# Output product of token tile pairs as seven block products in place of eight

**Trace summary.** One profiled execution on the slowest core, in us unless ns is written; L12 is line 12 of the kernel. 1 busy time (PEld: TensorE's weight loads), 2 busy tenths in 40 slices (PEclk: granted clock), 3 DMA queues, 4 the chain that ended last, 5 costly groups with the idle time before them and its releaser, 6 DMA issues.

```text
span 2039.3 us, 32609 instructions; the slowest of 8 cores (2036.9 to 2039.3 us)
## 1 busy us (share of the span) xinstructions
PE 1998.7 (98%) x10872; PEld 986.7 (48%) x10872; DVE 1091.2 (54%) x1600; ACT 578.3 (28%) x1122; POOL 365.2 (18%) x698
## 2 busy tenths in 40 slices
PE   6899999999999999999999999999999999999998
PEld 3445544444454554444454455444445455544443
DVE  4665555545565555554557555554554745555433
ACT  4431222223333122222233212222333321222211
POOL 4500011033320001103331001111333100110011
PEclk9999999999999999999999999999999999999999
DMA  8631344386432225519623214453761431353243
GB/s 226 113 65 32 68 67 64 57 181 190 115 63 54 43 58 83 75 39 217 184 76 68 59 32 84 63 77 67 215 187 37 78 67 32 52 75 50 83 145 134
DMA packets 132022, 187.35 MB, mean 92 GB/s; under 512 B 71442, under 2 KB 77202, under 8 KB 131860
## 3 DMA queue, kind: packets, MB, share of 16 engines
q0 software_dynamic: 41040, 71.39, 23.8%
q1 hardware_dynamic: 90820, 113.89, 18.7%
HBM read 198.79 MB, written 42.35 MB: 118 GB/s over the span
## 4 chain that ended last, share of the span: by engine, by line
PE 77%; DVE 8%; POOL 7%; issue 5%; ACT 2%; DMA 1%; ACTq 0%; DVEq 0%; POOLq 0%; SPq 0%
PE ps L462 62%; PE ps L794 7%; PE ps L541 6%; POOL sb_stats L455 5%; DVE sb_ar L441 3%; DVE sb_ar L437 3%; POOL sb_stats L453 1%; ACT sb_hbuf L433 1%; PE ps L701 1%; DMA sb_ring<-w_v 1%; PE ps L671 1%; ACT sb_ar L433 1%; DVE sb_ar L632 1%; DMA sb_wout<-x_in 0%; ACTq L200 0%
## 5 line engine op out<-in xcount | busy, mean ns | idle before, releaser
L462 PE MATMUL ps<-sb_hT,sb_ring 128*128 128x512 bf16 (+1 forms) x7040 | 1323.7, 347 | 1.2 <-DVE sb_mix L573 1.1
L462 PEld LDWEIGHTS ps<-sb_hT,sb_ring 128*128 128x128 bf16 x7040 | 627.2, 98 | 643.3 <-issue 1.4
L433 ACT ACTIVATE sb_ar<-ps 128x512 f32<-128x512 f32 (+3 forms) x576 | 356.9, 621 | 865.2 <-PE ps L462 544.4
L794 PE MATMUL ps<-sb_wout,sb_mix 128*128 128x512 bf16 x2176 | 470.3, 379 | 0.0
L794 PEld LDWEIGHTS ps<-sb_wout,sb_mix 128*128 128x128 bf16 x2176 | 212.9, 98 | 256.8
L389 POOL DMA_DIRECT2D sb_ring<-w_t x176 | 94.9, 542 | 977.2 <-PE ps L462 535.3
L437 DVE TENSOR_TENSOR sb_ar<-ps,sb_ar 128x512 f32<-128x512 f32 (+1 forms) x240 | 145.7, 607 | 158.1 <-PE ps L462 154.2
L541 PE MATMUL ps<-sb_ring,sb_hT 128*128 128x512 bf16 x1088 | 184.6, 331 | 13.4 <-DVE sb_mix L573 6.7
L441 DVE SCALAR_TENSOR_TENSOR sb_ar<-sb_pcx,sb_convw,sb_ar 128x512 f32<-128x512 f32 x192 | 144.3, 752 | 92.0 <-ACT sb_ar L767 81.6
L437 DVE TENSOR_TENSOR sb_pcx<-ps,sb_ar 128x512 f32<-128x512 f32 x96 | 66.4, 692 | 207.7 <-PE ps L462 207.7
L455 POOL TENSOR_TENSOR sb_stats<-sb_stats,sb_neghalf 128x1 f32<-128x1 f32 x204 | 163.5, 802 | 30.9 <-POOL sb_stats L453 1.1
(11 more groups left out here) (58 smaller groups left out, 539.6 us busy)
## 6 DMA issues: line engine op xcount, KB each, us to landing
sb_ring<-w_t POOLq DMA_DIRECT2D x176, 256.0 KB, 5.5
x_mid<-sb_ar SPq DMA_DIRECT2D x51, 512.0 KB, 3.3
sb_ar<-x_mid SPq DMA_DIRECT2D x51, 512.0 KB, 4.6
sb_wout<-w_out POOLq DMA_DIRECT2D x64, 256.0 KB, 9.5
sb_ar<-x_in SPq DMA_DIRECT2D x25, 512.0 KB, 5.4
y_o<-sb_ar SPq DMA_DIRECT2D x17, 512.0 KB, 3.0
sb_ring<-w_v POOLq DMA_DIRECT2D x32, 192.0 KB, 12.1
sb_wout<-x_in SPq DMA_DIRECT2D x9, 512.0 KB, 8.3
```

The costliest lines, as they stand in the source:

```text
L433: return emit(ACT, lambda a: a.activation(out=out, in_=in_, func=func, scale=scale, **kw), reads=reads, writes=writes)
L462: ins = pe.matmul(bank(b, n), lhsT=wa.ap[:, k, :], rhs=hT[:, k, c0:c0 + n], start=(k == 0), stop=(k == 7))
L794: ins = pe.matmul(bank(b + half), lhsT=mix[:, k, j * 128:(j + 1) * 128], rhs=wout[:, k, half * 512:(half + 1) * 512], start=(k == 0), stop ...
```

**Old kernel.**

| | before |
|---|---|
| median of 3 runs | 2041.59 us |
| the profiled execution's own time | 2040.35 us |
| its span on the slowest core | 2039.3 us |
| spans of the 8 cores | 2036.9 to 2039.3 us |
| granted TensorE clock | 0.997 to 0.998 of full |
| PE busy | 1998.7 us, 98% of the span |
| DVE, ACT, POOL busy | 54%, 28%, 18% |
| output product's matmuls (2176) | 470.3 us of PE |

**Computes.**

```python
h = rmsnorm(x, pre_g)
proj = h @ w_in                                   # 1024 -> u, v, z_a, p, z_b, xc, bg, cg, z_c
a_out, vn = chunk_gmlp(u, v, v_g, w_s, b_s)       # 6 heads x 128
b_out = pool_mixer(p, ...)                        # 4 groups x 128
c_out = short_conv(xc, bg, cg, ...)               # 6 heads x 128
mix = concat(a_out*silu(z_a), b_out*silu(z_b), c_out*silu(z_c))   # width 2048
out = mix @ w_out                                 # 2048 -> 1024
x = x + rmsnorm(out, post_g)
```

**Change tried.** Token tiles 0 to 15 go in pairs (t1, t2) = (2p, 2p+1), with tile 16 multiplied first as before. Blocks of the left side are the two tiles (rows) by the two halves of the 2048 mixing columns, A11, A12, A21, A22; the weights are split in the same way, B11 to B22, each 1024 by 512. Seven products of 8 matmuls each give the four output blocks. They need sums of weight blocks, formed once per layer (T3, T2, T1 in stage C, T4 after the product of tile 16, over B12), and sums of the tiles' blocks, four bf16 operations of 128x1024 per pair (`s_job`). Partial results are joined in PSUM, with three copies by ACT and two additions by DVE per pair. T3 and T1 lie in weight slots whose tiles have been used, T2 in the new `tex`; for its 8 KB a partition the scratch of the dynamic DMA is set to 8192. The norms of the two tiles of a pair are interleaved with the next pair's products, and the first four v products of the next layer follow the last pair. The v weights no longer pass the ring: they are loaded into the mixing columns of tiles 0 to 5 (column blocks 0 to 7) while pairs 5 and 6 are multiplied, and the ring takes weights of the next layer only from its v stage on.

```diff
-    nc = bass.Bass("TRN2", target_bir_lowering=False)
+    nc = bass.Bass("TRN2", target_bir_lowering=False, dynamic_dma_scratch_size=8192)
...
+        tex = sb("tex", [128, 8, 512], BF16)
...
-            if not pending:
+            if not pending or pending[0].lay > st["lay"]:
...
-            a.n, a.src = 6, w_v[l]
+            a.ap, a.kres = mix[:, 0:8, 0:WA], [Res() for _ in range(8)]
...
+        def load_wv(l, ks, ex=()):
+            wv = W[l]["v"]
+            for k in ks:
+                emit(POOL, lambda g: g.dma_start(out=mix[:, k, 0:WA], in_=w_v[l][:, k * WA:(k + 1) * WA]),
+                     writes=[wv.kres[k]], dsem=d_wv[k], extra=ex)
...
+                    load_x(l, NT - 1)
                     load_x(l, 0)
+                    slots_a = prev_slots
+                    slots_b = wz.slots + wc.slots + wx.slots + wb.slots
...
+                    if c == 5:
+                        if ci == 4:
+                            job = Out(l, slots_a, slots_b)
+                            job.t3()
+                        elif ci == 0:
+                            job.t2()
+                        elif ci == 1:
+                            job.s_job(0)
...
+            job.t1()
+            return job
...
-        def out_mm(j):
-            ci = min(j // 4, 4)
-            b = alloc_banks(2)
-
-            def f(pe):
-                for k in range(16):
-                    for half in range(2):
-                        ins = pe.matmul(bank(b + half), lhsT=mix[:, k, j * 128:(j + 1) * 128],
-                                        rhs=wout[:, k, half * 512:(half + 1) * 512],
-                                        start=(k == 0), stop=(k == 15))
-                return ins
-            emit(PE, f, reads=[R_mix[k][ci] for k in range(16)] + R_wout, writes=[bank_res[b], bank_res[b + 1]])
-            return b
-
...
+                self.B11, self.B12 = wout[:, 0:8, 0:512], wout[:, 0:8, 512:1024]
+                self.B21, self.B22 = wout[:, 8:16, 0:512], wout[:, 8:16, 512:1024]
+                self.T3, self.T1, self.T2 = four(slots_a), four(slots_b), tex[:]
...
+            def t3(self):
+                self.dve(self.T3, self.B22, self.B12, ALU.subtract, self.rlo + self.rhi, self.rT3)
+
+            def t2(self):
+                self.dve(self.T2, self.T3, self.B11, ALU.add, self.rT3 + self.rlo, self.rT2)
+
+            def t1(self):
+                self.dve(self.T1, self.B22, self.T2, ALU.subtract, self.rT2 + self.rhi, self.rT1)
+
+            def t4(self):
+                self.dve(self.B12, self.B21, self.T2, ALU.subtract, self.rT2 + self.rlo + self.rhi, self.rT4,
+                         extra=[self.plain_tok])
+
+            def blk(self, h, t):
+                return mix[:, 8 * h:8 * h + 8, t * 128:(t + 1) * 128]
+
+            def mixw(self, h, t):
+                ci = min(t // 4, 4)
+                return [R_mix[k][ci].w for k in range(8 * h, 8 * h + 8)]
+
+            def s_job(self, p):
+                t1, t2 = 2 * p, 2 * p + 1
+                Rt = self.Rt
+                flat = lambda ap: ap.rearrange("p (k t) -> p k t", k=8)
+                if p == 0:
+                    s1, s2, s4 = ((flat(hbuf[:, i, :]), R_hb[i]) for i in range(3))
+                else:
+                    t = NT - 1 if p == 1 else 2 * (p - 2)
+                    i = p % 2
+                    s1, s2 = (self.blk(1, t), Rt[1][t]), (self.blk(0, t), Rt[0][t])
+                    s4 = (flat(pcx[:, i * PW:i * PW + 512].bitcast(BF16)), R_pc[i])
+                s3 = (self.blk(0, t2), Rt[0][t2])
+                self.S[p] = (s1, s2, s3, s4)
+                ex = self.mixw(0, t1) + self.mixw(1, t1)
+                A11, A12, A21, A22 = self.blk(0, t1), self.blk(1, t1), self.blk(0, t2), self.blk(1, t2)
+                self.dve(s1[0], A21, A22, ALU.add, [Rt[0][t2], Rt[1][t2]], [s1[1]], ex)
+                self.dve(s2[0], s1[0], A11, ALU.subtract, [s1[1], Rt[0][t1]], [s2[1]], ex)
+                self.dve(s4[0], A12, s2[0], ALU.subtract, [Rt[1][t1], s2[1]], [s4[1]], ex)
+                self.dve(s3[0], A11, A21, ALU.subtract, [Rt[0][t1]], [s3[1]], ex)
+
+            def prod(self, lhs, rhs, rhs_res, b, first, ex=()):
+                def f(pe):
+                    for k in range(8):
+                        ins = pe.matmul(bank(b), lhsT=lhs[0][:, k, :], rhs=rhs[:, k, :], start=(first and k == 0),
+                                        stop=(k == 7), skip_group_check=not first)
+                    return ins
+                emit(PE, f, reads=[lhs[1]] + rhs_res, writes=[bank_res[b]], extra=ex)
+
+            def plain(self):
+                t = NT - 1
+                b = self.bs = 4
+
+                def f(pe):
+                    for k in range(16):
+                        for half in range(2):
+                            ins = pe.matmul(bank(b + half), lhsT=mix[:, k, t * 128:(t + 1) * 128],
+                                            rhs=wout[:, k, half * 512:(half + 1) * 512],
+                                            start=(k == 0), stop=(k == 15))
+                    return ins
+                self.plain_tok = emit(PE, f, reads=[R_mix[k][4] for k in range(16)] + R_wout +
+                                      [self.Rt[0][t], self.Rt[1][t]], writes=[bank_res[b], bank_res[b + 1]])
+
+            def banks(self, p):
+                b = 4 * (p % 2)
+                return b, b + 1, b + 2, b + 3
+
+            def post_sq(self, j):
+                b = self.row(j)
+                br = [bank_res[b], bank_res[b + 1]]
+                tm = 8 + (seq(j) % 2) * 2
+                si = self.si[j] = alloc_stat()
+                act(ar[:, tm, :].bitcast(BF16), ps[:, 512 * b:512 * b + D], AF.Square, reads=br,
+                    writes=[R_ar[tm], R_ar[tm + 1], R_stat[si]], scale=float(D) ** -0.5, accum=stats[:, si:si + 1])
+                rstd(si)
+
+            def post_g(self, j):
+                b = self.row(j)
+                si = self.si[j]
+                tm = 8 + (seq(j) % 2) * 2
+                stt(ar[:, tm:tm + 2, :].rearrange("p a b -> p (a b)"), ps[:, 512 * b:512 * b + D],
+                    stats[:, si:si + 1], post_bc[:], ALU.mult, ALU.mult,
+                    reads=[bank_res[b], bank_res[b + 1], R_stat[si], R["post"]], writes=[R_ar[tm], R_ar[tm + 1]])
+
+            def post_add(self, j):
+                tm = 8 + (seq(j) % 2) * 2
+                x, rx = xap(j)
+                tt(x, x, ar[:, tm:tm + 2, :].rearrange("p a b -> p (a b)"), ALU.add, rx + [R_ar[tm], R_ar[tm + 1]], rx)
+                sp_dma((y_o if self.last else x_mid)[j], x, rx, [R_xd[j]], d_xst[j])
+                if self.last and 4 <= seq(j) + 3 < NT:
+                    load_x(self.l, seq(j) + 2)
+
...
+            def c22(self, n):
+                X, Z, Y, Wb = self.banks(n)
+                self.dve(bank(Wb), bank(Y), self.p5, ALU.add, [bank_res[Y], self.rp5], [bank_res[Wb]])
+
+            def p4(self, n):
+                t2 = 2 * n + 1
+                X, Z, Y, Wb = self.banks(n)
+                self.prod((self.blk(1, t2), self.Rt[1][t2]), self.B12, self.rlo + self.rT4, Y, False)
+
+            def run(self):
+                l, last = self.l, self.last
+                prev2 = lambda n: NT - 1 if n == 0 else 2 * n - 1
+                self.plain()
+                load_x(l, 1)
+                load_x(l, 2)
+                NP = (NT - 1) // 2
+                vstat = {}
+                for n in range(NP + 1):
+                    cur = n < NP
+                    t1 = 2 * n
+                    X, Z, Y, Wb = self.banks(n)
+                    if cur:
+                        s1, s2, s3, s4 = self.S[n]
+                        A11, A12 = (self.blk(0, t1), self.Rt[0][t1]), (self.blk(1, t1), self.Rt[1][t1])
+                        self.prod(s1, self.T1, self.rT1, Z, True)
+                    elif not last:
+                        st["bank"] = 0
+                        v_mm(l + 1, 0, alloc_banks(2))
+                    if n >= 1:
+                        self.nsq(prev2(n - 1))
+                        self.c22(n - 1)
+                    if cur:
+                        act(self.p5, bank(Z), AF.Copy, reads=[bank_res[Z]], writes=[self.rp5],
+                            extra=toks_of([R["samp"]]))
+                    if n >= 1:
+                        self.post_g(2 * n - 2)
+                        self.post_add(2 * n - 2)
+                    if cur:
+                        self.prod(A11, self.B11, self.rlo, X, True, self.mixw(0, t1))
+                        act(bank(Y), bank(X), AF.Copy, reads=[bank_res[X]], writes=[bank_res[Y]])
+                    elif not last:
+                        v_mm(l + 1, 1, alloc_banks(2))
+                    if n >= 1:
+                        self.nsq(2 * n - 2)
+                    if n == 0:
+                        self.t4()
+                    if n + 1 < NP:
+                        self.s_job(n + 1)
+                    if n >= 1:
+                        self.p4(n - 1)
```

(161 more changed lines are left out.)

**Outcome.** Change in run time: -0.52%.

The changed kernel took 2030.8 and 2031.1 us, against 2041.4 us before: ratio 0.9948, 95% interval 0.9924 to 0.9972.

A forecast was written before the change was run, and what follows sets the result against it. The prediction took PE to bound the output stages, with DVE becoming joint limit. It summed 2041.6 - 55 + 7 + 3 + 1 = 1997 us and predicted 1996 us, range 1984 to 2012.

The forecast's parts named there:

- the matmuls left out: Output stages: 8 of 64 matmuls fewer per pair, 1.73 us, over 32 pairs in four layers, 55 us on PE's path.
- a full DVE: Pairs of layers 0 to 2: 0.3 us given back on each of 24 pairs, 7 us, as DVE equals PE.
- the three layer ends: Ends of layers 0 to 2: 3 us charged in all for the fourth v product waiting for PSUM banks.
- the very end: End of the last layer, which has no next norm: 1 us charged.
- The bank wait: At a layer's end the fourth v product waits for the last pair's banks, about 2 us more; earlier stalls 0.45 and 1.90.
- DVE as joint limit: Pairs in layers 0 to 2: DVE work of 11.7 us, some 12.2 with gaps, equals PE's 12.1 us.
- The bf16 sums: Four sums of 128x1024 per pair on DVE, estimated at 0.69 us each from 552 ns for 768 bf16 elements.
- The 12.2 us for a pair: DVE's time per pair in layers 0 to 2: 11.7 us of operations plus short gaps between dependent ones.
- The rival in which the bf16 sums run at the fp32 rate: On DVE: sums take 1.23 us each, a pair about 14.4 us, PE waits, about 2046 us; chance of slower 0.04.

**Why the prediction was right or wrong.**

The direction was right and the size was wrong: 10.5 us were gained where 45 had been forecast. The forecast took 55 us off for the matmuls left out, gave 7 back for a full DVE, 3 for the three layer ends and 1 for the very end. (These terms add up to 1997.6 us; it says 1997 in the sum and 1996 at the end, which changes nothing here.)

**The step that failed is the charge of 3 us for the three layer ends.** It took them for a change of PSUM bank waits alone. What the ends of layers 0 to 2 cost in its place, on the slowest core: 22.0 us of PE waits behind a copy by ACT, 14.5 us behind DVE for PSUM banks, 3.9 us for the v weights, and about 10 us because PE went on at half the clock after such waits. The main cause is the first. Means over the eight cores and their ranges, us ("another order" puts the square, scaling and addition of tile 15 ahead of the first v row's norm):

| kernel | PE behind ACT's copy | PE behind DVE's scaling | PE for v weights | mean span |
|---|---|---|---|---|
| changed | 10.7 (5.6 to 22.0) | 12.3 (9.0 to 14.5) | 4.9 (2.5 to 6.7) | 2020.0 |
| with two more norm buffers | 0 | 8.2 (4.3 to 15.3) | 10.3 (5.0 to 12.7) | 2006.9 |
| with buffers and another order | 0 | 6.7 (4.4 to 7.8) | 9.0 (6.6 to 13.7) | 2005.2 |
| the same, without the v weight loads of layers 1 to 3 | 0 | 8.8 (every core) | 1.4 (0.5 to 3.4) | 1996.3 |

- **The main cause, the chain behind a transpose.** ACT writes each tile's squares into one of three norm buffers, which a DMA transpose has to leave first. The transpose of tile 9 took 13.7 us to land where the median is 3.0, ACT waited 11.3 us for its buffer, and the copy behind it in ACT's order held up the pair's last product. The forecast looked at the engines and not at this buffer. Slow transposes were not new (up to 11.7 us in the kernel before, on a core where ACT waited 1.2 us for them in all and PE not at all); what was new is that they reached ACT and PE. With two more norm buffers alone, and the transposes still at up to 12.9 us, the kernel took 2013.8 us in place of 2030.9: 17 us, half of the missing 34. With the v weight loads left out instead (eight transfers of 192 KB a layer, during the last pairs), the longest transpose took 8.8 us and this wait was at most 0.7 us on any core.
- **The loads also reach PE directly.** With the buffers in place the waits for the v weights rose from a mean of 4.9 to 10.3 us. With buffers and another order the kernel took 2011.2 us with the loads and 1999.6 us without: about 12 us hang on the loads beyond ACT's wait.
- **The bank wait was charged too low.** About 2 us an end were foreseen, against stalls of that size before, and 3 us charged in all; it was 14.5 us. It does not come from the loads (16.4 us on a core with them left out) but from the order of work: the scaling of tile 15, which frees the banks of the fourth v product, stood behind the first v row's statistics and evacuation and two norms. Without the loads, the other order brought it from about 16 to 8.8 us on every core. With the loads in place the same edit gave 2.6 us in the time, which is hardly clear of the noise.
- **The clock after the waits was put at nothing.** In the kernel before the granted clock of core 4 was 1.00 from 80 to 1990 us. In the changed kernel it fell to 0.50 at each layer's end, when PE had waited; 8 matmuls then took 3.57 us in place of 1.89. The estimate of 10 us is half of the 20.0 us that PE worked at this clock. With the buffers, the other order and no loads, the cores with at most 3.4 us at 0.50 behind the layer ends took 1993.0 to 1997.6 us, those with 10.2 or 13.7 us of it 1998.9 to 1999.9 us. No run varied the clock alone.
- **The matmuls left out: right.** The forecast put 1.73 us a pair on PE's path, 55 us in all, and a pair took 12.1 us in the trace, as forecast. PE's busy time on one core fell by 43.4 us; the 10 us at half clock account for most of the difference. (The 55.8 us between the two pages compare different cores, one of them with 205 matmul records missing.)
- **DVE as joint limit: nearly right, a little too dear.** The bf16 sums were estimated at 0.69 us and took 0.687; the PSUM additions took 0.694. The step to it has a slip, without effect: 552 ns for 768 bf16 elements is 0.72 ns for each, six tenths of what the fp32 addition takes (1226 ns for 1024) and not under half. The 12.2 us for a pair were too many: DVE was busy 10.4 to 11.05 us of a pair's 12.1, since independent operations overlap a little (two scalings of 1.28 us took 2.48 us together) where gaps had been added. PE waited for DVE's additions for 4.4 us in all, where 7 were charged. The rival in which the bf16 sums run at the fp32 rate did not happen. The Trainium skill, VectorE: DVE Perf Modes, "The perf-mode tier table", has `tensor_tensor` in bf16 from SBUF at twice the fp32 rate; here it is 0.687 us beside 1.22 us for the fp32 addition of the same size, 1.8 times, which nearly agrees.
- **The slowest core counts.** The mean of the cores fell by 18.3 us and the slowest by 9.3 us in the profiled executions, in part because ACT's wait was 22.0 us on one core and 5.6 to 10.6 us on the others. The forecast had no term for that.
- **How far the account closes.** With the buffers, the other order and no loads the kernel took 1999.6 us, 3 us from the sum of 1997 us. In part this is luck: that kernel leaves work out, and it still has 8.8 us of bank waits where 3 were charged and up to 6 us lost at half clock by the same estimate where none were charged, against 4.7 us for DVE's additions where 7 were.
- **The halved scratch of the dynamic DMA costs nothing:** set in the kernel before alone, it gave 2040.4 us, ratio 1.000.

Whether the loads could be spread or placed so that PE waits for nothing was not tried.

**What to carry to other kernels.**

When matmuls are taken away, look next at the seams between stages: list for each in-order engine what it waits for there, DMA included, and what stands behind it in its order. If a scratch output goes into a buffer that a DMA transpose still reads, one late transpose stops everything behind it in that engine's order. Price a wait of PE with what follows it: here a wait of some us at a layer's end was followed by matmuls at half the clock. And a wait that is taken away at one point is worth only what the next one leaves: 10.7 us less behind ACT brought 5.4 us more for the v weights. When two runs are compared, compare the same core, or all of them: the slowest cores of two runs can differ in a wait by 9 us where the means differ by 1.6.

**What was not expected of the hardware.**

With the v weight loads left out and the order of work as in the changed kernel, a pause of about 5.6 us at the end of a layer, and a few us at 0.50 behind it, were followed on some cores by a long stretch at a granted clock of 0.81, neither the 1.2 nor the 2.4 GHz level. Core 2 in that kernel, in windows of 10 us (the granted clock is the third number from the right):

```profile
530.00:540.00 10.00, 4.99 (x16) 2.39 (x17) 7.03 (x7) 2.76 (x7) 2.68 (x8) 0.68 0.36 106
...
550.00:560.00 10.00, 9.91 (x52) 5.57 (x52) 3.06 (x3) 2.70 (x6) 4.54 (x11) 0.81 0.69 95
...
690.00:700.00 10.00, 9.91 (x57) 5.13 (x57) 4.62 (x10) 1.47 (x3) 1.05 (x2) 0.81 0.33 54
...
710.00:720.00 10.00, 9.95 (x69) 5.38 (x69) 5.41 (x11) 1.47 (x3) 1.05 (x2) 1.00 0.34 54
```

PE was busy all through it and at work before the pause; only the rate differed (from 620 to 640 us it ran 45 matmuls in 10 us, and core 7, in the same stage at a granted clock of 1.00, ran 55). The stretch lasted some 160 us and cost that core about 27 us; core 7, with the same program and the same pause, had 1.00 from 550 us on and ended 52 us earlier, since core 2 had two such stretches. It came on two neighbouring cores together, on one to three of the four pairs, in every execution of the two kernels with the old order and no v weight loads. With the work of tile 15 put ahead of that of the first v row, two more norm buffers and pauses under 3 us, it came in none of three executions; in the fourth a whole die had a mean clock of 0.81 to 0.82. A pause alone does not bring it on: in the profiled execution of the changed kernel core 4 paused for 10.4 us, and no core had such a stretch. There the pauses differ from core to core, here all eight have 5.4 to 6.1 us. That it follows a pause that all cores make at the same time is a guess that fits these numbers; no run varied the pause alone.

The Trainium skill, TensorE: Matmul & The Clock Gate, "Seeing it yourself", tells of a peak-current limiter that takes a whole die to 13/16 of the clock, 81.2%, while its cores run dense matmuls. The level of 0.81 agrees. The extent does not: here it took single pairs of cores of a die, and let go of them again after some 160 us of unbroken matmuls.
